# A slot table in place of the selection products of an expert loop

**Profile.** One profiled execution on the slowest core, in us unless ns is written; L12 is line 12 of the kernel. 1 busy time (PEld: TensorE's weight loads), 2 busy tenths in 40 slices (PEclk: granted clock), 3 DMA queues, 4 the chain that ended last, 5 costly groups with the idle time before them and its releaser, 6 DMA issues.

```text
span 562.7 us, 7634 instructions
## 1 busy us (share of the span) xinstructions
PE 531.6 (94%) x2749; PEld 344.8 (61%) x2749; DVE 263.4 (47%) x791; ACT 162.6 (29%) x384; POOL 85.2 (15%) x103
## 2 busy tenths in 40 slices
PE   4999999998999999989898999999999999999993
PEld 3788888886767788878743343434343434444882
DVE  0799797645737664522640323232313131313653
ACT  3211311115367699232430101010101010203433
POOL 4000061713325206500000000000000000000000
PEclk9999999999999999999999999999999999999997
DMA  8833444487875578789989988999999999999001
GB/s 335 277 146 144 146 144 146 156 226 276 211 248 165 178 294 342 281 266 425 370 314 408 422 331 338 398 425 421 422 422 422 420 423 421 422 419 395 4 0 77
DMA packets 35692, 164.27 MB, mean 292 GB/s; under 512 B 5768, under 2 KB 12744, under 8 KB 19664
## 3 DMA queue, kind: packets, MB, share of 16 engines
q1 hardware_dynamic: 25200, 140.27, 64.2%
q0 software_dynamic: 5920, 21.27, 10.6%
q10 hardware_dynamic: 4544, 2.37, 1.6%
HBM read 155.06 MB, written 8.84 MB: 291 GB/s over the span
## 4 chain that ended last, share of the span: by engine, by line
PE 92%; DVE 4%; issue 1%; ACT 1%; POOL 1%; DVEq 0%; POOLq 0%; ACTq 0%
PE ps L1011 25%; PE ps L1273 20%; PE ps L1112 10%; PE ps L1303 10%; PE ps L1248 5%; PE ps L1336 5%; PE ps L960 2%; PE ps L1206 1%; PE ps L1175 1%; PE ps L1002 1%; PE ps L1200 1%; PE ps L978 1%; PE ps L1213 1%; PE ps L1037 1%; PE ps L1034 1%
## 5 line engine op out<-in xcount | busy, mean ns | idle before, releaser
L1011 PE MATMUL ps<-u,ring 128*128 128x264 f32 x640 | 143.9, 386 | 0.0
L1011 PEld LDWEIGHTS ps<-u,ring 128*128 128x128 f32 x640 | 121.4, 190 | 21.5 <-issue 0.8
L1273 PE MATMUL ps<-ring,xraw 128*64 128x512 f32 x464 | 102.8, 595 | 5.0 <-DVE glu L1783 4.9
L1273 PEld LDWEIGHTS ps<-ring,xraw 128*64 128x64 f32 x464 | 33.1, 137 | 63.3 <-issue 62.5
L1112 PE MATMUL ps<-cat,ring 128*128 128x264 f32 x256 | 58.0, 387 | 1.5 <-DVE cat L1624 1.5
L1303 PE MATMUL ps<-ring,xraw 128*64 128x512 f32 x256 | 58.5, 598 | 0.7 <-ACT xraw L923 0.7
L1112 PEld LDWEIGHTS ps<-cat,ring 128*128 128x128 f32 x256 | 48.4, 190 | 10.6 <-DVE cat L1624 1.9
L650 POOL DMA_INDIRECT xbc<-u_rows,slot_tok x8 | 7.6, 948 | 252.0 <-DVE slot_tok L1738 252.0
L1303 PEld LDWEIGHTS ps<-ring,xraw 128*64 128x64 f32 x256 | 16.9, 136 | 32.1 <-issue 28.8
L575 POOL TENSOR_TENSOR glu<-asg 128x256 f32<-128x256 f32 x8 | 21.4, 2669 | 96.1 <-ACT asg L722 96.1
L1783 DVE COPY glu<-ps 128x264 f32<-128x264 f32 x8 | 3.5, 432 | 68.2 <-PE ps L1313 68.2
(11 more groups left out here) (301 smaller groups left out, 617.9 us busy)
## 6 DMA issues: line engine op xcount, KB each, us to landing
ring<-in_w_moe SPq DMA_DIRECT2D x90, 1024.0 KB, 14.6
ring<-in_w_in SPq DMA_DIRECT2D x20, 1024.0 KB, 5.1
ring<-in_w_out SPq DMA_DIRECT2D x8, 1024.0 KB, 6.4
ring<-in_state_s POOLq DMA_DIRECT2D x8, 512.0 KB, 10.6
out_h_s_out<-ring POOLq DMA_DIRECT2D x8, 512.0 KB, 7.2
ring<-in_w_pleg SPq DMA_DIRECT2D x4, 1024.0 KB, 23.0
glu<-bc_rows POOLq DMA_DIRECT2D x4, 512.0 KB, 8.0
ring<-bc_rows POOLq DMA_DIRECT2D x4, 512.0 KB, 8.1
```

The source lines that it names most:

```text
L1011: ins = mm(ps[:, BANK[n], 0:T], wv[:, k, q * P:(q + 1) * P], u[:, k, :], start=(k == 0), stop=(k == KD - 1))
L1273: ins = mm(ps[e * CAP:(e + 1) * CAP, gu, :], xg[:, 4 * hf + k, e * CAP:(e + 1) * CAP], wk, start=(hf == 0 and k == 0), stop=(hf == 1 and k ...
```

**Old kernel.**

| | before |
|---|---|
| time, median of 3 | 563.99 us (563.0 to 564.38) |
| span of the profiled execution | 562.7 us |
| PE busy | 531.6 us, 94% of the span |
| DVE busy | 263.4 us, 47% |
| ACT busy | 162.6 us, 29% |
| POOL busy | 85.2 us, 15% |
| moved by DMA | 164.27 MB, mean 292 GB/s |
| chain that ended last | PE 92%, DVE 4% |
| expert steps 1 to 8 | 291.2 to about 518 us |
| steps 7 and 8 begin | 461.14 and 489.80 us |

**Task.**

```python
def hier_moe(u, w_rg, b_rg, w_re, b_re, w_gate_e, w_up_e, w_down_e):
    t = u.reshape(-1, shp[-1])                       # 264 x 1024
    p_grp = softmax(t @ w_rg + b_rg)                 # 4 groups
    g_val, g_idx = top_k(p_grp, 1)
    le = (t @ w_re + b_re).reshape(-1, 4, 4)         # 4 experts in each
    le_sel = einsum('tge,tg->te', le, one_hot(g_idx[:, 0]))
    e_val, e_idx = top_k(softmax(le_sel), 2)
    wts = g_val * e_val / sum(e_val)
    eid = g_idx * 4 + e_idx
    combine = sum(one_hot(eid, 16) * wts[..., None], axis=1)
    for e in range(16):                              # d_model 1024, d_ff 512
        hdn = silu(t @ w_gate_e[e]) * (t @ w_up_e[e])
        out = out + combine[:, e:e + 1] * (hdn @ w_down_e[e])
```

**Modification.** Before the steps, one table is made that holds, for each of the 128 slots and each possible step, the token number and the weight. It comes from six products of a slot's one-hot matrix with the entries of the tokens, in step 1 between gate and up. A step then reads its token numbers out of the table (one vector operation), makes the scatter matrix by comparing a row of token numbers with the table's column, and gives the weight to the scalar engine as the scale of the copy of the step's output. The per-step selection matrices, the slot product and the turning of the weighted matrix go. The next step's rows are turned between the scatter and the down product instead of in the middle of down. `select_rows` and `turn_selected`, which bring step 1 its rows, stay.

```diff
+NSTEP = PAIRS * MAXQ + 1
...
+            g.iota(iota_e, [[1, PAIRS], [0, 2]], base=0, channel_multiplier=0, allow_small_or_imprecise_dtypes=True)
+            g.iota(iota_q, [[1, NSTEP]], base=0, channel_multiplier=0, allow_small_or_imprecise_dtypes=True)
+            g.iota(iota_t, [[1, T]], base=0, channel_multiplier=0, allow_small_or_imprecise_dtypes=True)
...
+                act.wait_ge(selt_ready, step)
                 for o in range(2):
                     act.wait_ge(y_done[o], step)
-                    a.activation(ysb[:, 4 * o:4 * o + 4].rearrange("p c n -> p (c n)"), ps[:, 3 + o, :], ACT.Copy)\
+                    a.activation(ysb[:, 4 * o:4 * o + 4].rearrange("p c n -> p (c n)"), ps[:, 3 + o, :], ACT.Copy,
+                                 scale=slot_w)\
                         .then_inc(ytok_ready[o], 1)
...
-            def slot_tokens():
-
-                for t, (_, tn) in enumerate(TOK):
-                    ins = mm(ps[:, 5, 0:1], sel[0:tn, t, :], tokid[0:tn, t:t + 1], start=(t == 0), stop=(t == 2))
-                ins.then_inc(tok_psum, 1)
+            def slot_table():
+
+                pe.wait_ge(entries_ready, 1)
+                for k, slots in enumerate((slot1, slot2)):
+                    for t, (_, tn) in enumerate(TOK):
+                        ins = mm(ps[:, 5, 0:2 * NSTEP], slots[0:tn, t, :],
+                                 entries[0:tn, k, t].rearrange("p s v -> p (s v)"), start=(k == 0 and t == 0),
+                                 stop=(k == 1 and t == 2))
+                ins.then_inc(table_psum, 1)
...
                     if c == 0:
-                        pe.wait_ge(selt_ready, step + 1)
+                        pe.wait_ge(selt_ready, step)
                     if c % 4 == 0:
                         pe.wait_ge(ytok_ready[c // 4], step)
                     if c >= 4:
...
             def expert_step(step, landed, gate_tiles, behind):
 
                 pe.wait_ge(xg_ready, step)
-                pe.wait_ge(selt_ready, step)
                 if behind > 1:
                     pe.wait_ge(sc_added, KD * step - 2 * KD)
 
                 for gu in range(2):
                     if gu == 1:
-                        pe.wait_ge(sel_ready, step + 1)
-                        slot_tokens()
                         if behind:
                             pe.wait_ge(hid_ready, step - 1)
+                        else:
+                            slot_table()
                     for hf in range(2):
                         for k in range(4):
                             for e in range(2):
...
                 ins.then_inc(hidt_psum, 1)
                 if behind:
                     scatter(step - 1, range(4, KD), SC, KD * step - 2 * KD)
+                pe.wait_ge(xgt_loaded, 16 * step)
+                turn_rows()
+                if behind:
                     pe.wait_ge(sc_added, KD * step - 2 * KD + 6)
                 pe.wait_ge(hidt_ready, step)
                 pe.wait_ge(pw_ready, KD)
                 for hf in range(2):
-                    if hf == 1:
-                        pe.wait_ge(tok_ready, step)
-                        pe.wait_ge(xgt_loaded, 16 * step)
-                        turn_rows()
                     for k in range(2):
                         for o in range(2):
                             for e in range(2):
...
                                     ins.then_inc(moe_used[j], 1)
                                 elif k == 1 and hf == 1 and e == 1:
                                     ins.then_inc(y_done[0], 1)
-
-                pe.wait_ge(selw_ready, step)
-                for t, (t0, tn) in enumerate(TOK):
-                    ins = tr(ps[:, 2, t0:t0 + tn], selw[0:tn, t, :], ident[0:tn, 0:tn])
-                ins.then_inc(selt_psum, 1)
...
-            def keep_tokens(n):
-
-                dve.wait_ge(tok_psum, n)
-                v.tensor_copy(slot_tok[:, 0:1], ps[:, 5, 0:1]).then_inc(tok_ready, 1)
-
             dve.wait_ge(r_act, 1)
             link(v.tensor_reduce(gsum, gexp, AX.X, ALU.add))
             dve.wait_ge(r_act, 2)
...
             link(v.tensor_tensor(gsum, gsum, w2, ALU.mult))
             link(v.reciprocal(w1, gsum))
             link(v.tensor_tensor(w2, w1, e2, ALU.mult))
-            dve.sem_inc(selt_ready, 1)
+            by_step = p_both.rearrange("p k t e -> p (k t) e")
+            link(v.tensor_tensor(by_step, a_both.rearrange("p k t e -> p (k t) e"),
+                                 iota_e.unsqueeze(1).to_broadcast([P, 6, 16]), ALU.mult))
+            link(v.tensor_reduce(s_both, p_both, AX.X, ALU.add))
+            link(v.scalar_tensor_tensor(out=s_both, in0=q_both, scalar=float(PAIRS), in1=s_both, op0=ALU.mult, op1=ALU.add))
+            v.scalar_tensor_tensor(out=l_both, in0=s_both, scalar=-float(P), in1=gs_both, op0=ALU.mult, op1=ALU.add)
+            link(v.tensor_scalar(tokid, tokid, -float(T), None, ALU.add))
+            in_step = entries[:, :, :, :, 1]
+            link(v.tensor_tensor(in_step, iota_q.unsqueeze(1).unsqueeze(1).to_broadcast([P, 2, 3, NSTEP]),
+                                 s_both.unsqueeze(3).to_broadcast([P, 2, 3, NSTEP]), ALU.is_equal))
+            link(v.tensor_tensor(entries[:, :, :, :, 0], in_step,
+                                 tokid.unsqueeze(1).unsqueeze(3).to_broadcast([P, 2, 3, NSTEP]), ALU.mult))
+            v.tensor_tensor(in_step, in_step, w_both.unsqueeze(3).to_broadcast([P, 2, 3, NSTEP]), ALU.mult)
+            for k, slots in enumerate((slot1, slot2)):
+                ins = v.tensor_tensor(slots, iota_s.unsqueeze(1).to_broadcast([P, 3, P]),
+                                      l_both[:, k].unsqueeze(2).to_broadcast([P, 3, P]), ALU.is_equal)
+            ins.then_inc(entries_ready, 1)
+            dve.wait_ge(table_psum, 1)
+            in_psum = ps[:, 5, 0:2 * NSTEP].rearrange("p (s v) -> p s v", v=2)
+            v.tensor_copy(table[:, :, 1], in_psum[:, :, 1])
+            v.tensor_scalar(table[:, :, 0], in_psum[:, :, 0], float(T), None, ALU.add).then_inc(table_ready, 1)
+            dve.wait_ge(table_ready, 1)
             dve.wait_ge(routes, 1)
             end = dve.value_load(nsteps[0:1, 1:2], min_val=PAIRS + 1, max_val=PAIRS * MAXQ + 1)
             added = dve.value_load(nsteps[0:1, 2:3], min_val=KD * (PAIRS - 1), max_val=KD * (PAIRS * MAXQ - 1))
...
 
             def route_step(step, behind):
 
-                for t in range(3):
-                    v.tensor_scalar(selw[:, t, :], iota_s, gs1[:, t, :], w1[:, t, :], ALU.is_equal, ALU.mult)
-                    ins = v.tensor_scalar(seltmp[:, t, :], iota_s, gs2[:, t, :], w2[:, t, :], ALU.is_equal, ALU.mult)
-                ins.then_inc(sel_steps, 1)
-                dve.wait_ge(sel_steps, step * 3 - 2)
-                v.tensor_tensor(selw, selw, seltmp, ALU.add).then_inc(selw_ready, 1)
-
-                v.tensor_scalar(gs1, gs1, -2.0 * CAP, None, ALU.add)
-                v.tensor_scalar(gs2, gs2, -2.0 * CAP, None, ALU.add).then_inc(sel_steps, 1)
-                dve.wait_ge(sel_steps, step * 3 - 1)
                 dve.wait_ge(xg_psum, step)
-                make_sel().then_inc(sel_steps, 1)
-                dve.wait_ge(sel_steps, step * 3)
-                add_sel().then_inc(sel_ready, 1)
-                keep_tokens(step)
+                v.tensor_scalar(slot_tok[:, 0:1], table[:, step, 0:1], float(T - 1), None, ALU.min).then_inc(tok_ready, 1)
                 dve.wait_ge(silu_ready, step)
                 dve.wait_ge(up_done, step)
                 v.tensor_tensor(hid, silu_e, ps[:, 1, :], ALU.mult).then_inc(hid_ready, 1)
...
                     if behind > 1:
                         dve.wait_ge(sc_added, KD * step - 2 * KD)
                     add_rows(KD * step - 2 * KD, SC)
-                dve.wait_ge(selt_psum, step)
-                v.tensor_copy(selt, ps[:, 2, 0:T]).then_inc(selt_ready, 1)
+                v.tensor_copy(slot_w, table[:, step - 1, 1:2])
+                v.tensor_scalar(selt, iota_t, table[:, step - 1, 0:1], None, ALU.is_equal).then_inc(selt_ready, 1)
 
```

More of the change, by code:

```diff
@@ L160, in build @@
         sel = a0[:, 3072:3456].rearrange("p (t n) -> p t n", t=3)
-        selw = a0[:, 3456:3840].rearrange("p (t n) -> p t n", t=3)
+        slot2 = a0[:, 3456:3840].rearrange("p (t n) -> p t n", t=3)
+        iota_t = a0[:, 3840:3840 + T]
         xgt = a0[:, 0:D]
@@ L170, in build @@
         selt = c0[:, 0:T]
-        seltmp = c0[:, 384:768].rearrange("p (t n) -> p t n", t=3)
+        slot1 = c0[:, 384:768].rearrange("p (t n) -> p t n", t=3)
+        entries = c0[:, 1152:1152 + 12 * NSTEP].rearrange("p (k t s v) -> p k t s v", k=2, t=3, v=2)
         iota_s = c0[:, 768:896]
@@ L194, in build @@
         gs1, gs2 = [small(825 + 3 * i, 3, 1) for i in range(2)]
+        w_both = small(771, 2, 3)
+        table = small(180, NSTEP, 2)
+        iota_e = small(910, 16)
+        iota_q = small(926, NSTEP)
+        s_both, l_both = [small(970 + 6 * i, 2, 3) for i in range(2)]
+        slot_w = r0[:, 982:983]
```

(7 more changed lines are left out.)

**Estimate beforehand.** The prediction took the weight stream at 421 GB/s as the bound, hiding most of the tensor engine's saving: 564.0 - 3.5 (catching up) - 1.2 (tail) - 0.3 (earlier stream) = 559.0 us, 8 times in 10 within 555.5 to 561.5.

**After the run.** About level: a run takes 0.47% more time than it did.

The changed kernel takes 566.93 us (median of 8, 565.57 to 569.13); the kernel before, run beside it, 564.18 us (median of 8). The ratio is 1.0047, interval 1.0029 to 1.0065: 2.7 us slower, where 5 us faster had been forecast.

A forecast was written before the change was run, and what follows sets the result against it.

The forecast's parts named there:

- About 16 us of tensor engine time saved, hidden by the stream of weights: Expert steps: removing selection waits (7 x 1.40 us) and slot products (8 x 0.84 us) saves about 16 us, mostly not seen.
- The ceiling of the stream is 421 GB/s: Weight loads from 350 us on: 421 GB/s in almost every slice is taken as the most the stream can reach.
- The forecast's 29.9 us of the stream for a step: Expert steps: twelve weight tiles, 12.58 MB at 421 GB/s, need 29.9 us, more than a step takes.
- In step 1 a wait of 2 us, which eats that step's saving, and the stream ends where it did: Step 1: gather about 1 us later, rows' turn waits 2 us; stream up to 2 us earlier, likeliest 0.3 us.
- The last expert tile lands at 510 us and is used at 513.5, so 3.5 us are left to gain: End of the expert steps: the tensor engine can catch up with the weight stream by only 3.5 us.
- 1.2 us in the tail, after the last step: After the last expert step: a further saving of about 1.2 us.
- The strongest way to slower: the first gather later by a further 7 us, 566 us: Step 1: table chain delays the gather, step 2 frees slots later, stream shifts, 566 us; chance of slower 0.05.

**Why the prediction was wrong.**

The kernel became 2.7 us slower, and the main cause is step 1: the gather of the next rows starts 3.0 us later there than before (1.1 us because the table's products are longer than the slot product, 1.9 us for two copies and two register loads of the vector engine), while the change moves the turn that needs those rows 3.2 us forward. The tensor engine stood idle for 3.65 us and then ran the turn and the down product at half clock, which cost 0.93 us (1.97 instead of 1.04) and 1.62 us (8.71 instead of 7.09) more. Step 1 took 31.69 us instead of 26.53, step 2 freed its weight slots later, and the stream of weights, which is saturated from about 354 us to its end, was late by as much: the last up tile of step 8 landed at 507.1 us, and at 500.1 us with the turn put back in step 1, 7.0 us apart, where the starts of step 2 lie 7.2 us apart. Putting the turn back in step 1 alone gave 561.25 us, 3.1 us faster than the kernel before (564.39 us); keeping the turn's new place and making the table and the first token numbers earlier gave 560.69 us.

Point by point:

- *About 16 us of tensor engine time saved, hidden by the stream of weights.* Right in kind, and the saving was larger. With half of the down tiles' loads left out in steps 4 to 8, so that nothing waited for weights, the changed kernel took 548.92 us (a single execution), at 25.82 us a step instead of the 28.7 us before. From step 2 to the last scatter it needed 181.0 us, the kernel before 200.6 and the changed kernel with all loads 197.8: of 19.6 us saved there, 2.8 us were seen. Step 1, which the forecast counts as well, saved nothing between gate and up, as the table's products take 1.96 us there and the slot product took 0.84. And useless products of 5.5 us in steps 3 to 8 made the kernel with the turn put back only 0.67 us slower, while its waits for weights fell from 11.4 to 5.5 us.
- *The ceiling of the stream is 421 GB/s.* It held: 420 to 423 GB/s in all saturated slices after the change too. The Trainium skill, "DMA: Bandwidth & Descriptors", section "Where 436 GB/s comes from", puts the ceiling of the sixteen ports at 435 GB/s, and the trace agrees, 421 GB/s being 3% below it. The same section says that for loads from HBM a limit of about 358 GB/s binds; here nearly all the bytes come from HBM (155 of 164 MB) and the slices show 421, so the measurement decides. The forecast's 29.9 us of the stream for a step leaves out the gather, whose 128 rows of 4 KB count in the same rate: 13.1 MB / 421 GB/s = 31.1 us (an estimate), and the last steps of the changed kernel measured 31.1 us.
- *In step 1 a wait of 2 us, which eats that step's saving, and the stream ends where it did.* This is the step that failed. The delay of the gather was forecast as 1 us and was 3.0: 1 us is about what the longer products alone cost, and the 1.9 us of the vector engine were missing. The wait was 3.65 us; the half clock behind it, 2.55 us, was not in the sum at all; and the step saved less than the 2 us that the wait was set against (with the table earlier, and no stand, it took 25.32 us, 1.2 us less than before). Instead of coming out even, step 1 lost 5.2 us. The last up tile landed at 507.1 us instead of 501.0; 2.2 us of that lie ahead of step 1.
- *The last expert tile lands at 510 us and is used at 513.5, so 3.5 us are left to gain.* This failed too, though it did not turn the sign. In the trace of the kernel before it landed at 512.2 us (its load started at 489.1 and took 23.1), which leaves 1.3 us. And the tile that binds is another: between up and down lie the scatter and the turn of the hidden rows, 4.2 us of tensor work without weights (504.68 to 508.88 us), in which the down tiles catch up. The tight place is the second half of up. In the same trace, the load of its last tile, and the weight load of the tensor engine (PEld) that uses it:

```profile
L486 SPq DMA_DIRECT2D ring<-in_w_moe x1: 333/333/333, 476.8 to 476.8; - x1
...
DMA to landing us min/median/max: 24.2/24.2/24.2
```

```profile
501.03 0.26 PEld L1273 LDWEIGHTS ps<-ring,xraw 128*64 128x64 f32 x3 [0.18 <-DMA ring<-in_w_moe]
```

  The tile lands at 476.8 + 24.2 = 501.0 us; the kernel before needed it at about 501.2 (half of the way from the start of up, 497.66, to the scatter, 504.68). There was nothing to spare, and not 3.5 us: the weight load itself waited 0.18 us for this tile. Its last step was already as early as the stream allowed. No product waited, so a list of the products' waits does not show it; the list of the weight loads' waits does.
- *1.2 us in the tail, after the last step.* Right: from the second half of up to the last scatter before took 518.38 - 501.17 = 17.2 us, and 15.8 us in the changed kernel (507.08 to 522.90) as with the turn put back in step 1, 1.4 us less.
- *The strongest way to slower: the first gather later by a further 7 us, 566 us.* The mechanism was the right one, and it had a chance of 0.05. That its 566 us lie beside the measured 566.9 is luck: the gather was later by 2 us more than forecast and not by 7, and the rest came from the clock behind the stand and from the slack that the stream did not have.

The sum comes near: of the profiled executions, step 1 lost 5.16 us and the stretch from step 2 to the last scatter gained 2.8 (200.6 to 197.8 us), 2.4 us in all, against 2.75 us between the medians. With the turn put back step 1 gained 0.15 us and the rest 2.5 us (1.4 us of it the tail), against 3.1 us between the medians. From the last scatter to the end, where the code is the same, the profiled executions took 44.3 us before, 43.8 after the change and 43.2 with the turn put back, which nothing here explains.

The half clock was not tried by itself: no run had the stand without it. Its share is read from the durations in the trace of the changed kernel and in that of the kernel with half of the down loads left out, which has the stand too (3.30 us, then 1.97 us for the turn and 8.90 for the down product). In all eight executions of the changed kernel the mean granted clock of the whole span was 0.981 to 0.992, in all four with the turn put back 0.997 or 0.998; in the eight of the kernel before that were run beside these it was 0.992 to 0.998, so this mean alone would be a weak sign.

**What to carry to other kernels.**

Where a stream of loads is saturated, work taken off the compute engine turns into waits, and what counts is when the stretch starts: look for the last thing ahead of it that frees the buffers, and guard the critical path there, even if it is one pass of a loop. For the slack of a prefetch, lay the landing of each tile beside its use, tile by tile through the step; the last tile need not be the tight one, and that no product waits doesn't mean slack: here only a weight load waited, for 0.18 us. When an operation is moved ahead in a loop, check its producer in the first pass by itself: in the changed kernel's last step but one the gather started 29 us before the turn that needs its rows, in the first step 5.6 us before the place of that turn.

**What the runs showed of the hardware that was not expected.**

A stand of 3.65 us cost 6.2 us in all: the tensor engine was granted 1.2 GHz behind it (0.50 in the window from 314 to 318 us) and 0.77 on average in the next 4 us. The nine waits of the products for weights, 1.3 us at the longest, left it at 1.00 (354 to 523 us). The Trainium skill, "TensorE: Matmul & The Clock Gate", section "What's actually happening", says that the throttled clock is the default state and that activity releases it; the trace agrees, at 0.50 after the stand and 1.00 where nothing waits. In the routing stage, with gaps of 1.6 us at most, the profiled execution of the kernel before kept the full clock and that of the changed kernel did not (mean 0.68 from 274 to 278 us), which cost 1.65 us; of two further kernels with the same routing stage, one began step 1 2.1 us later than the other. A difference of that size ahead of the changed code, in single executions, says nothing of the change.

The start of a load on SP, the engine that issues them, took 0.33 us at the median, at most 0.55 us before the change and up to 2.4 us after it, where the tensor engine waits for weights. The load of the last up tile of step 8, after the change:

```profile
L494 SPq DMA_DIRECT2D ring<-in_w_moe x1: 2369/2369/2369, 479.8 to 479.8; - x1
...
DMA to landing us min/median/max: 27.3/27.3/27.3
```

The landing lies 27.3 us after the start, 3.1 us more than before, with the same rate of the stream. That fits loads that queue behind one another; no run tests it.

The waits for weights that the profile lists for the tensor engine's products (nine, 11.3 us) fell short of what the waiting cost (16.8 us by the run with half of the down loads left out), and those that it lists for the weight loads (thirteen, 21.2 us) went beyond it. The profile models the ends of pipelined products, so its gaps among them are not exact; the length of a step is the safer measure.
